# Another order of the experts, a router that reads rows before they are normalised, and final sums on TensorE

**Profiler page.** How to read it: one execution, slowest core, us unless ns; L and a number is a source line. 1 busy time by engine, 2 the same in 40 slices (tenths; PEclk the granted TensorE clock), 3 DMA queues, 4 the chain that set the end, 5 groups by cost and what they waited for, 6 DMA issues and landing times.

```text
span 1014.1 us, 33138 instructions
## 1 busy us (share of the span) xinstructions
PE 885.1 (87%) x10073; PEld 650.0 (64%) x10074; DVE 722.8 (71%) x1084; ACT 484.1 (48%) x929; POOL 294.4 (29%) x345
## 2 busy tenths in 40 slices
PE   3999999999999995599999998999789996798900
PEld 3999999999678884356666664656446553454500
DVE  5489999989872225768788886877558765585848
ACT  6611111111652213177777775766557664474723
POOL 1300000000000000245666664655236452353500
PEclk8999999999999995699999998999789997989865
DMA  7611101110183338777769999999999999999976
GB/s 240 228 43 42 51 33 63 42 42 1 62 319 118 124 103 300 264 281 271 301 220 389 407 407 407 407 408 405 408 408 407 406 407 408 405 407 405 401 285 273
DMA packets 85310, 268.80 MB, mean 265 GB/s; under 512 B 12440, under 2 KB 20816, under 8 KB 85280
## 3 DMA queue, kind: packets, MB, share of 16 engines
q1 hardware_dynamic: 77504, 251.47, 64.4%
q0 software_dynamic: 7776, 16.94, 4.7%
HBM read 249.74 MB, written 22.94 MB: 269 GB/s over the span
## 4 chain that ended last, share of the span: by engine, by line
PE 61%; DMA 21%; DVE 7%; issue 4%; ACT 3%; SPq 1%; POOL 1%; DVEq 1%; ACTq 0%; POOLq 0%
PE ps L1499 15%; DMA raw<-in_w_down 11%; PE ps L1328 10%; PE ps L1330 10%; PE ps L1329 10%; DMA raw<-in_w_up 8%; PE ps L1525 8%; PE ps L1482 2%; PE ps L1423 2%; PE ps L1337 1%; PE ps L1476 1%; SPq L459 1%; PE ps L1502 1%; DVE ys L1312 1%; DVE ys L1314 1%
## 5 line engine op out<-in xcount | busy, mean ns | idle before, releaser
L1499 PE MATMUL ps<-gate_cur,xt 128*32 128x256 f32 x1264 | 320.5, 398 | 27.8 <-DVE up_cur L1258 23.7
L1502 PE MATMUL ps<-raw,xt 128*32 (+1 forms) x1264 | 321.3, 398 | 0.0
L1500 PE MATMUL ps<-up_cur,xt 128*32 128x256 f32 x1264 | 320.5, 398 | 0.0
L1501 PE MATMUL ps<-up_cur,xt 128*32 128x256 f32 x1264 | 320.5, 398 | 0.0
L1258 DVE COPY up_cur<-raw 128x1024 f32 (+1 forms) x240 | 155.4, 693 | 113.7 <-DMA raw<-in_w_up 69.4
L1499 PEld LDWEIGHTS ps<-gate_cur,xt 128*32 128x32 f32 x1264 | 135.2, 113 | 138.7 <-DVE up_cur L1258 29.6
L797 ACT COPY gate_cur<-raw 128x512 f32 (+1 forms) x320 | 184.1, 619 | 74.0 <-DMA raw<-in_w_gate 65.6
L1264 DVE COPY down_cur<-raw 128x1024 f32 (+1 forms) x316 | 199.4, 693 | 4.7 <-PE ps L1525 0.8
L618 POOL DMA_INDIRECT y_rows<-y_sb,sidx_cur x79 | 100.9, 1277 | 201.7 <-ACT y_sb L822 197.6
L1525 PE MATMUL ps<-down_cur,ht 128*32 128x256 f32 x2528 | 154.4, 384 | 1.7 <-ACT ht L816 1.1
L1328 PE MATMUL ps<-xn_hi,wi_hi 128*128 128x346 f32 (+1 forms) x480 | 155.1, 323 | 0.6 <-DVE xn_lo L898 0.6
(11 more groups left out here) (216 smaller groups left out, 1134.0 us busy)
## 6 DMA issues: line engine op xcount, KB each, us to landing
raw<-in_w_gate SPq DMA_DIRECT2D x128, 512.0 KB
raw<-in_w_up SPq DMA_DIRECT2D x128, 512.0 KB
raw<-in_w_down SPq DMA_DIRECT2D x128, 512.0 KB
stage<-in_w_in SPq DMA_DIRECT2D x20, 512.0 KB, 3.3
ys<-y_rows SPq DMA_DIRECT2D x16, 512.0 KB, 9.2
x_in<-in_x SPq DMA_DIRECT2D x8, 512.0 KB, 4.1
stage<-in_w_out SPq DMA_DIRECT2D x8, 512.0 KB, 3.4
x_res<-in_x SPq DMA_DIRECT2D x8, 512.0 KB, 5.0
```

Source lines behind the costliest of these rows:

```text
L1499: mm(ps[32:64, par, 0:HF], x_k, gate_cur[q][:, j, :], start=start, stop=stop)
L1500: mm(ps[64:96, par, 0:HF], x_k, up_cur[q][:, F * j:F * j + HF], start=start, stop=stop)
L1501: mm(ps[96:P, par, 0:HF], x_k, up_cur[q][:, F * j + HF:F * j + F], start=start, stop=stop)
L1502: ins = mm(ps[0:32, par, 0:HF], x_k, gate_of(base, q, j), start=start, stop=stop)
```

**Starting point.**

| what | value |
|---|---|
| median of three runs | 1015.8 us (1013.98 to 1016.85) |
| the profiled execution | 1015.87 us, span 1014.1 us |
| TensorE (PE) busy | 885.1 us, 87% |
| VectorE (DVE) busy | 722.8 us, 71% |
| ScalarE (ACT) busy | 484.1 us, 48% |
| GpSimd (POOL) busy | 294.4 us, 29% |
| DMA over the span | 268.80 MB, 265 GB/s |
| chain that ended last | PE 61%, DMA 21%, DVE 7%, issue 4%, ACT 3% |

**Reference program.**

```python
h = h + jnp.concatenate([a, s], axis=-1) @ w_out[l]      # a, s: two convolution branches
hn = rms_norm(h, norm_ffn_g[l]).reshape(-1, D_MODEL)
expert_id, expert_w = hierarchical_route(                # best group of 4, then best 2 of its 8 experts
    hn, w_router_group[l], b_router_group[l], w_router_expert[l], b_router_expert[l])
moe = routed_experts(hn, expert_id, expert_w, w_exp_gate[l], w_exp_up[l], w_exp_down[l])
#   per expert: (silu(x @ w_gate[e]) * (x @ w_up[e])) @ w_down[e], 512 wide
h = h + moe.reshape(bsz, t_len, D_MODEL)
out = rms_norm(h, final_norm_g)[:, N_META:]
```

**Patch.** The places of experts 3 to 31 are shifted (`SHIFT`), and the place is looked up in a row made earlier in place of being computed after the count. The router transposes `h` itself; the gain of the norm is multiplied into the router's weights, and the logits are multiplied by the inverse deviation. The loop over tile pairs on TensorE is unrolled. Some steps of VectorE between the logits and the tables change places. The loops over slots test once per pair. At the end TensorE forms the weighted sums of tiles 0, 1, 3, 5 and 6 in PSUM, with diagonal matrices made by ScalarE. The diff is whole but for declarations of new tiles and semaphores.

```diff
--- before.py
+++ after.py
@@ -55,10 +55,12 @@
 PAIRS = MAX_LAST // 2 + 1
 EPS = 1e-6
 FIX = 3
-MOD, STRIDE = NE - FIX, 8
+MOD, STRIDE, SHIFT = NE - FIX, 8, 7
 DIV, DIV_BITS = 565, 14
-assert all((STRIDE * k * DIV) >> DIV_BITS == STRIDE * k // MOD for k in range(MOD))
+assert all(((STRIDE * k + SHIFT) * DIV) >> DIV_BITS == (STRIDE * k + SHIFT) // MOD for k in range(MOD))
 QD = D // 4
+Z_PE = (0, 1, 3, 5, 6)
+Z_BANK = (0, 2, 4, 6, 0)
 RING = 5
 ORDER = [(q, j) for j in range(NJ) for q in (GL, UU)] + [(q, j) for j in range(NJ) for q in (CC, VV, BB)]
 AT = {block: n for n, block in enumerate(ORDER)}
@@ -239,6 +244,7 @@
     h_in = at("h_in", [P, NT, D], F32, RB)
 
     stage = at("stage", [P, NC, D], F32, ST)
+    diag = at("diag", [P, 2, len(Z_PE), P], F32, ST)
 
     r = Bump(SM, SM + 6624)
     ident = r("ident", [P, P])
@@ -427,6 +440,7 @@
             sp.dma_start(stage[:, WO_SLOT[k], :], w_out[k * P:(k + 1) * P, :]).then_inc(wo_full[k], 16)
         sp.dma_start(w_rt_sb[:], w_rt.rearrange("(k p) n -> p k n", p=P)).then_inc(param_in[2], 16)
         sp.dma_start(b_rt_b[:], b_rt.partition_broadcast(P)).then_inc(param_in[3], 16)
+        sp.dma_start(g_cols[:], g_ffn.rearrange("(k p) -> p k", p=P), allow_slow_non_contiguous=True).then_inc(param_in[4], 16)
 
         for n in range(RING, NB):
             low_half(sp.wait_ge, n - RING)
@@ -484,6 +498,7 @@
 
         for h in range(2):
             sp.wait_ge(h_out[h], 16 * NT // 2)
+        sp.wait_ge(hturned, NT)
         for c in range(4, NC):
             load_chunk(2, c, RAW[2])
         sp.wait_ge(tables, 1)
@@ -846,29 +861,40 @@
         gate_copy(1, 3, *after)
         up3_copy(1, *after)
         with act.Fori(0, PAIRS) as i:
-            for par in range(2):
-                s = 2 * i + par
-                with act.If(s < last):
-
-                    after = place_of(s + 2)
-                    ht_copy(s)
-                    xt_copy(s + 2, par)
-                    for q in range(3):
-                        gate_copy(s + 2, q, *after)
-                    silu(s + 1, 1 - par)
-                    gate_copy(s + 2, 3, *after)
-                    up3_copy(s + 2, *after)
-                    y_copy(s, par)
-                with act.Else():
-                    with act.If(s < last + 1):
+            with act.If(2 * i < last + 1):
+                for par in range(2):
+                    s = 2 * i + par
+                    with act.If(s < last):
+
+                        after = place_of(s + 2)
                         ht_copy(s)
+                        xt_copy(s + 2, par)
+                        for q in range(3):
+                            gate_copy(s + 2, q, *after)
+                        silu(s + 1, 1 - par)
+                        gate_copy(s + 2, 3, *after)
+                        up3_copy(s + 2, *after)
                         y_copy(s, par)
-
-
+                    with act.Else():
+                        with act.If(s < last + 1):
+                            ht_copy(s)
+                            y_copy(s, par)
+
+
+        for i, t in enumerate(Z_PE):
+            for k in range(2):
+                nc.scalar.activation(diag[:, k, i, :], ident[:], ACT.Copy, scale=wk[:, k, t:t + 1]).then_inc(diag_done, 1)
         load_table(ACT.Sqrt)
+        z_dve = 0
         for t in range(NT):
-            act.wait_ge(z_done, t + 1)
-            own.step(nc.scalar.activation(f_sq[:], ys[:, t, 0, :], ACT.Square, accum_out=stat[:, 0, FC + t:FC + t + 1]))
+            if t in Z_PE:
+                act.wait_ge(zp_done, Z_PE.index(t) + 1)
+                z = z_banks(Z_PE.index(t))
+            else:
+                z_dve += 1
+                act.wait_ge(z_done, z_dve)
+                z = ys[:, t, 0, :]
+            own.step(nc.scalar.activation(f_sq[:], z, ACT.Square, accum_out=stat[:, 0, FC + t:FC + t + 1]))
             nc.scalar.activation(stat[:, 1, FC + t:FC + t + 1], stat[:, 0, FC + t:FC + t + 1], ACT.Sqrt, bias=eps[:],
                                  scale=1.0 / D).then_inc(froot, 1)
 
@@ -1076,7 +1102,9 @@
         def logits(t, par):
             dve.wait_ge(rt_done, t + 1)
             o = logit[:, bass.ds(t, 1), :].rearrange("p a n -> p (a n)") if not isinstance(t, int) else logit[:, t, :]
-            v.tensor_tensor(o, ps[:, 6 + par, 0:NL], b_rt_b[:], ALU.add).then_inc(lg_done, 1)
+            inv_std = stat[:, 2, bass.ds(t + BC, 1)] if not isinstance(t, int) else stat[:, 2, BC + t:BC + t + 1]
+            v.scalar_tensor_tensor(out=o, in0=ps[:, 6 + par, 0:NL], scalar=inv_std, in1=b_rt_b[:],
+                                   op0=ALU.mult, op1=ALU.add).then_inc(lg_done, 1)
 
         m_low_half(0, False)
         wo_low(0)
@@ -1092,6 +1120,9 @@
         normalise(1)
         normalise(2)
         normalise(3)
+        dve.wait_ge(param_in[2], 16)
+        dve.wait_ge(param_in[4], 16)
+        v.tensor_tensor(w_rt_sb[:], w_rt_sb[:], g_cols[:].unsqueeze(2).broadcast_to([P, KD, NL]), ALU.mult).then_inc(w_rt_scaled, 1)
         dve.wait_ge(g2_in, 16)
         dve.wait_ge(param_in[3], 16)
         h_rows(0, 0, 16)
@@ -1115,18 +1146,26 @@
         h_rows(7, 1, 64)
         hn_rows_of(7, 1, 48)
         logits(6, 0)
-        logits(7, 1)
-        dve.wait_ge(lg_done, NT)
-
-
         dve.wait_ge(rconsts, 8)
         step = own.step
         step(v.tensor_scalar(tie[:], iota_e[:], -1.0, float(NE - 1), ALU.mult, ALU.add))
         step(v.tensor_scalar(lead[:], iota_e[:], -1.0, 3.0, ALU.mult, ALU.add))
         step(v.tensor_scalar(lead[:], lead[:], 0.0, float(NE * (2 * SEQ + 2)), ALU.max, ALU.mult))
         step(v.tensor_tensor(tie[:], tie[:], lead[:], ALU.add))
+        step(v.scalar_tensor_tensor(out=junk[:], in0=tie[:], scalar=1.0, in1=ident[:, 0:NE], op0=ALU.mult, op1=ALU.mult,
+                                    accum_out=tie_c[:, 0:1]))
         step(v.tensor_scalar(e_mask[:], part[:], float(NE), None, ALU.is_lt))
         step(v.tensor_tensor(e_col[:], e_mask[:], part[:], ALU.mult))
+        step(v.tensor_scalar(lead[:], iota_e[:], float(STRIDE), float(SHIFT - FIX * STRIDE), ALU.mult, ALU.add))
+        step(v.scalar_tensor_tensor(out=lead[:], in0=iota_e[:], scalar=float(FIX), in1=lead[:], op0=ALU.is_ge, op1=ALU.mult))
+        step(v.tensor_scalar(place_i[:], lead[:], float(DIV), None, ALU.mult))
+        step(v.tensor_scalar(place_i[:], place_i[:], DIV_BITS, None, ALU.arith_shift_right))
+        step(v.scalar_tensor_tensor(out=lead[:], in0=place_i[:], scalar=float(-MOD), in1=lead[:], op0=ALU.mult, op1=ALU.add))
+        step(v.scalar_tensor_tensor(out=place_row[:], in0=iota_e[:], scalar=float(FIX), in1=lead[:], op0=ALU.min, op1=ALU.add))
+        logits(7, 1)
+        dve.wait_ge(lg_done, NT)
+
+
         lg_g = logit[:, :, 0:NG]
         lg_e = logit[:, :, NG:NL].rearrange("p t (g e) -> p t g e", g=NG)
 
@@ -1181,15 +1220,10 @@
         step(v.scalar_tensor_tensor(out=junk[:], in0=count[:], scalar=1.0, in1=ident[:, 0:NE], op0=ALU.mult, op1=ALU.mult,
                                     accum_out=cnt))
         step(v.scalar_tensor_tensor(out=key_r[:], in0=count[:], scalar=float(NE), in1=tie[:], op0=ALU.mult, op1=ALU.add))
-        step(v.scalar_tensor_tensor(out=junk[:], in0=key_r[:], scalar=1.0, in1=ident[:, 0:NE], op0=ALU.mult, op1=ALU.mult,
-                                    accum_out=key_c))
+        step(v.scalar_tensor_tensor(out=key_c, in0=cnt, scalar=float(NE), in1=tie_c[:], op0=ALU.mult, op1=ALU.add))
         step(v.tensor_scalar(junk[:], key_r[:], key_c, 0.0, ALU.is_gt, ALU.add, accum_out=rank))
-        step(v.tensor_scalar(t_hi, rank, float(FIX), float(STRIDE), ALU.max, ALU.mult))
-        step(v.tensor_scalar(count_i[:, 1:2], t_hi, float(-FIX * STRIDE), float(DIV), ALU.add, ALU.mult))
-        step(v.tensor_scalar(count_i[:, 1:2], count_i[:, 1:2], DIV_BITS, None, ALU.arith_shift_right))
-        step(v.tensor_scalar(t_lo, rank, float(FIX), float(-FIX * STRIDE), ALU.min, ALU.add))
-        step(v.scalar_tensor_tensor(out=t_hi, in0=count_i[:, 1:2], scalar=float(-MOD), in1=t_hi, op0=ALU.mult, op1=ALU.add))
-        step(v.tensor_tensor(pos, t_hi, t_lo, ALU.add))
+        step(v.scalar_tensor_tensor(out=junk[:], in0=iota_e[:], scalar=rank, in1=place_row[:], op0=ALU.is_equal, op1=ALU.mult,
+                                    accum_out=pos))
         v.tensor_scalar(pos_b[:], ones[:], pos, None, ALU.mult).then_inc(place_in, 1)
         step(v.tensor_scalar(count_i[:, 0:1], cnt, float(TOK - 1), None, ALU.add))
         step(v.tensor_scalar(count_i[:, 0:1], count_i[:, 0:1], TOK.bit_length() - 1, None, ALU.arith_shift_right))
@@ -1199,11 +1233,12 @@
         v.tensor_scalar(here[:], iota_e[:], pos, None, ALU.is_equal).then_inc(place_in, 1)
         dve.wait_ge(place_out, 1)
         v.tensor_scalar(before[:], ps[:, 4, 0:NE], pos, None, ALU.is_gt).then_inc(place_in, 1)
-        weights()
         dve.wait_ge(place_out, 4)
         step(v.tensor_copy(s_beg[:], ps[:, 3, 0:NE]))
         step(v.tensor_copy(s_end[:], ps[:, 2, 0:NE]))
```

(165 more changed lines are left out.)

**Estimate beforehand.** Weight transfers were taken to set the expert stage's pace, with TensorE close behind. From 1015.8 us the terms -18, -3, +5, -3, -3 and 0 gave about 994 us, range 978 to 1005.

**Outcome.** The edit saved 1.8% of the run time.

The changed kernel takes 997.17 us (995.47 to 997.67) against 1015.21 us (1013.98 to 1016.85), four runs each. The ratio is 0.9817, 95% interval 0.9804 to 0.983: 18 us or 1.8% less. The profiled execution has a span of 995.5 us against 1014.1 us.

A forecast was written before the change was run, and what follows sets the result against it.

The forecast's parts named there:

- The hole in the queue of weight transfers: Expert stage: a medium expert replaces the largest in fourth place, its load comes about 18 us sooner, kept to end: -18 us.
- A smaller last expert shortens the tail: End of the expert stage: a smaller expert in the last place shortens the tail, -3 us.
- The router: PE's second-half projections wait from 285.18 to near 291 us for scaled router weights, less a 1.01 us wait: net +5 us.
- The steps between logits and tables: Between 391 and 421 us: earlier constants, fewer placement steps and weights moved behind the gather indices save 3 us.
- The end: Last 46 us: five sums on PE leave VectorE about 19 us of work; PE and 12 MB transfers bind instead, -3 us.
- the skipped empty iterations: Slot loops before the end: the skipped iterations lie under the wait for the last rows, so 0 us.
- The case of 7 us a tile: End, within the slower case (about 1028 us, slower 0.04): PE sums at half clock, about 7 us a tile, end 10 us later.

**Why the prediction was right, and where its steps missed.**

The forecast was 994 us, with a range of 978 to 1005 us; measured were 997.2 us. The main cause of the outcome is the order of the experts. With the order alone put back the kernel took 1014.2 us, 16.3 us more between the spans.

**The hole in the queue of weight transfers: right.** The forecast said that the six blocks of the largest expert, in the fourth place, hold back the load three places behind it for 36 us while four experts' transfers need only 65 of 104 us, and that a medium expert there brings that load about 18 us sooner, for -18 us at the end. The load came 18.3 us after the one ahead of it in place of 36.0 us. From there the transfers ran at 368 GB/s and more, where the kernel before had 272 GB/s on average from 431 to 535 us. The largest expert, now eleventh, left no hole: from 540 to 934 us the DMA share is 1.03 at 407 GB/s. From the tables to the last expert's load the gain is 16.9 us. The place of the large expert counts, and not only what stands fourth. With the largest expert sixth the fourth is small as in the change, but the ninth load came 12.3 us later and the kernel took 1006.1 us.

The Trainium skill, "DMA: Bandwidth & Descriptors", section "Where 436 GB/s comes from", gives 435 GB/s as the ceiling of the path into SBUF; the full stretches here show 407 GB/s, near under it, which fits transfers as the limit. The same section names about 358 GB/s as what binds a core's transfers from HBM; the 407 GB/s of this kernel, which runs on one core, lie above that, and the measurement decides.

**A smaller last expert shortens the tail by 3 us: wrong.** It brought 0. From the issue of the last expert's load to the end of the last block lie 35.9 us in both traces (930.96 to 966.88 us and 916.82 to 952.71 us). The forecast took the blocks behind the last load for the price. The last expert does have one block fewer. VectorE copies part of the weights for each block; these are its copies for the last expert, three blocks before:

```profile
947.64 2.02 DVE L1258 COPY up_cur<-raw 128x1024 f32 x3 [0.72 <-DMA raw<-in_w_up]
954.07 1.90 DVE L1258 COPY up_cur<-raw 128x1024 f32 x3 [0.77 <-issue]
959.71 1.96 DVE L1258 COPY up_cur<-raw 128x1024 f32 x3 [0.40 <-issue]
```

and two after:

```profile
934.33 0.69 DVE L1289 COPY up_cur<-raw 128x1024 f32 x1 [0.74 <-DMA raw<-in_w_up]
936.96 0.70 DVE L1289 COPY up_cur<-raw 128x1024 f32 x1 [1.94 <-DMA raw<-in_w_up]
939.80 0.69 DVE L1289 COPY up_cur<-raw 128x1024 f32 x1 [2.13 <-DMA raw<-in_w_up]
943.40 1.92 DVE L1289 COPY up_cur<-raw 128x1024 f32 x3
```

But it now waits 4.8 us for the chunks of that load, against 0.7 us, and the last block takes 9.3 us from this copy to its end in place of 7.2 us, TensorE's (PE's) last down projection 3.08 us in place of 1.93 us. These waits took the place of the block.

**The router, net +5 us at its end: +4.7 us, with two omissions that nearly cancel, which is luck.** The forecast had PE wait from 285 to 291 us for the scaled router weights, 6 us, and gave back 1 us for the transposes that no longer wait for the normalised rows. Both sizes are right at the third tile. The wait is 5.92 us; with the wait moved behind the third tile's projection that tile started at 297.43 us, 1.0 us earlier than before. Left out was, first, the clock: behind the wait PE's granted clock is 0.51 from 290.4 to 295 us, near the lower level of 1.2 GHz, against 1.00 before, and its matmuls of 512 columns start 0.43 us apart in place of 0.23 us, about 2 us for ten of them. Second, about 2 us come back in the last tiles: from the third tile's projection to the last logits lay 92.9 us and lie 90.8 us, and 90.7 us with the wait moved. PE's router product of the seventh tile, before and after:

```profile
381.16 3.63 PE L1423 MATMUL ps<-w_rt_sb,hn_t 128*128 128x36 f32 x16 [1.16 <-ACT hn_t L770]
...
387.99 1.98 PE L1467 MATMUL ps<-w_rt_sb,hn_t 128*128 128x36 f32 x16 [1.16 <-ACT hn_t L785]
```

Behind the same wait of 1.16 us the granted clock was 0.50 before and is 1.00 now; which part of the router's change does this, no run shows. In all the kernel with the wait moved reached the last logits 7.9 us earlier and took 988.3 us, so the wait was a loss of 8 to 11 us carried to the end: a late head delays the transfers at least one for one.

The Trainium skill, "TensorE: Matmul & The Clock Gate", section "Wait — 56ns, not 53.3ns?", says that matmuls of 512 columns start 426.7 ns apart at the lower clock and 215.7 ns at the full one. The trace agrees with the first (0.43 us) and is slightly above the second (0.23 us).

**The steps between logits and tables, -3 us: nearly right.** It is -1.9 us: from the last logits to the last step before the tables lay 29.6 us (391.37 to 421.01 us) and lie 27.7 us (396.03 to 423.73 us).

**The end: -3 us forecast, -4.4 us measured, with two steps wrong.** The forecast gave VectorE's sums on TensorE 3 us and the skipped empty iterations 0, because they lie under the wait for the last rows. In the old end they do: with the sums on VectorE the kernel took 1002.1 us with the skip and 1001.6 us without. But the sums on TensorE make its time after the last block part of the path. Without the skip it needs 13.9 us from its last block to its first end matmul, with it 5.9 us, and the kernel took 1003.4 us against 997.2 us. So the skip is what makes the sums on TensorE pay. Their price was also short. The forecast counted four matmuls of 512 columns a tile; the change issues six, as two more add `h`. The four took 3.5 us as forecast (10.46 us for three tiles, 7.03 us for two). The two that add `h` took 9.74 us for the first four tiles, under a granted clock of 0.72 where the same shape took 7.03 us before at the full one, and 1.88 us for the fifth. So PE is busy for 28.6 us, without a gap from 958.64 to 987.3 us, where the forecast's count gives 17.5 us. VectorE's work was sized well (about 19 us forecast, 18.5 us measured), and that PE would bind in its place is right in kind. The case of 7 us a tile did not come.

The sum of the terms was -22 us and 18 us came. By the spans the expert stage with its tail gave -16.9 us (forecast -18 and -3), the router +4.7 (+5), the steps behind it -1.9 (-3) and the end -4.4 (-3).

**What to carry to other kernels.**

Where transfers and compute are nearly equal and a ring of buffers couples them, look for the stretch in which the traffic falls while compute is full: a long item with no backlog of issued loads in front of it costs its excess once, and everything behind it moves. Before moving work to an idle engine, read how long that engine takes to reach the work after its last one; empty trips of a loop that cost nothing become part of the path.

A wait placed at the first convenient point can cost its idle time and a slower clock behind it, here 5.92 us and about 2 us. Put it ahead of the first reader.

**What was not expected of the hardware.**

- Eight loop iterations with nothing in them but false tests take PE some 8 us more than eight that are skipped by one test each (13.90 against 5.92 us), and ScalarE 5.2 us more (10.28 against 5.05 us). The Trainium skill, "Advanced Engine Details and Errata", section "Control Flow Timing", gives about 108 ns for a compare-and-branch; no run here measures a single one.
- After 5.92 us without work PE came back at the lower clock: 0.51 granted from 290.4 to 295 us and 1.00 from 295 to 304 us. After the 5.92 us ahead of the end sums it was 0.72 on average over the next 9.6 us. Behind a wait of 1.16 us ahead of the seventh tile's router product it was 0.50 in the kernel before and 1.00 in the changed one, and 16 matmuls of 36 columns took 3.63 and 1.98 us.
- A releaser in the trace can be an event that came long before: PE's 13.90 us are put down to ScalarE's diagonal matrices, which were begun 3.2 us before PE went on.
